# A scan in which each engine takes the steps of a round in a written order of its own

## What was changed

The three streams become more, and finer: side is parted into a (block r+1), e (block r-2) and p, a step is mostly one instruction or two, and `in_turn` takes the steps by a string written out for each of TensorE, ScalarE and VectorE. The instructions and their semaphores are the same; only their order in each queue differs. On ScalarE the copy of the first inverse level (`t.q0`) now stands ahead of the preparation's `a.exp` and `a.kp`; on VectorE `s.u0` and `t.w1` stand ahead of the steps that wait for `a.pp`, the six sums of `ada_w` (`x.0` to `x.5`) have new places, and `p.mod` stands ahead of `t.w2`; on TensorE the second low-rank product, the piece, the Gram products and the gate's product stand between other steps than before. GpSimd's queue is as it was.

```diff
--- before.py
+++ after.py
@@ -75,13 +75,23 @@
         return self.sem, b * self.n + self.place[name]
 
 
-def weave(*streams):
-
-    streams = [x for x in streams if x is not None]
-    while streams:
-        for x in list(streams):
-            if next(x, "end") == "end":
-                streams.remove(x)
+def in_turn(order, **streams):
+
+    for step in order.split():
+        stream = streams.get(step.split(".")[0])
+        if stream is not None:
+            next(stream, None)
+    for stream in streams.values():
+        assert stream is None or next(stream, "end") == "end"
+
+
+TENSOR_ORDER = """s.u0 a.z t.w0 a.a a.n s.t0 t.eye t.q0 t.w1 s.y0 a.v a.piece t.q1 s.u1 t.w2 s.t1 t.q2 s.y1 t.w3 s.u2
+    a.bt t.q3 s.t2 a.g01 s.y2 t.w4 a.g23 s.u3 t.q4 a.g a.bb t.w5 s.t3 a.bv t.q5 s.y3"""
+SCALAR_ORDER = """a.kk s.r0 a.sq a.sig e.sq a.a a.ln a.pp t.q0 a.exp s.r1 a.kp t.q1 e.ln t.q2 e.exp a.bt0 s.r2 a.bt1
+    w.first t.q3 t.q4 s.r3 a.uv t.q5 s.y w.second"""
+VECTOR_ORDER = """t.w0 a.cum a.max t.t0 s.u0 x.0 t.w1 s.stt0 a.dm s.sd0 a.dc x.1 t.t1 s.st0 a.ar x.2 a.kkn p.mod t.w2 s.u1 a.ar1
+    t.t2 s.sd1 a.bk1 a.bk t.w3 e.nrm s.st1 e.add a.bo0 s.u2 a.bo1 t.t3 a.g01 s.sd2 t.w4 a.g23 t.t4 x.3 e.out t.w5
+    s.u3 a.bo x.4 x.5"""
 
 
 class Gemm:
@@ -918,6 +928,8 @@
                         mm = pe.matmul(bank[:, i * T:(i + 1) * T], W2[:, i * P:(i + 1) * P], TH[:, :], start=True,
                                        stop=True)
                     mm.then_inc(aP.sem, 1)
+                yield
+                if b is not None:
                     bank = take("a", b, "a")
                     for i in range(2):
                         mm = pe.matmul(bank[:, i * T:(i + 1) * T], A2[:, i * P:(i + 1) * P], AL[:, :], start=True,
@@ -941,7 +953,6 @@
                                        start=True, stop=True)
                     mm.then_inc(s_adamm, 1)
                 yield
-                yield
                 if b is not None:
                     pe.wait_ge(*aV(b, "bk"))
                     for gg in range(2):
@@ -949,9 +960,10 @@
                         for m in range(4):
                             mm = pe.transpose(bank[:, m * P:(m + 1) * P], BK[:, 4 * gg + m, :], ident)
                         mm.then_inc(aP.sem, 1)
-                    yield
-                    pe.wait_ge(*aV(b, "ar0"))
-                    for gg in range(2):
+                yield
+                for gg in range(2):
+                    if b is not None:
+                        pe.wait_ge(*aV(b, "ar0"))
                         bank = [take("a", b, f"g{2 * gg + h}") for h in range(2)]
                         for m in range(4):
                             for h in range(2):
@@ -1264,9 +1280,9 @@
             walk_to(end_r)
             barrier(pe, tally)
             pe.wait_ge(s_m64, 16)
-            weave(side(-1))
+            in_turn(TENSOR_ORDER, a=side(-1))
             for r in range(10):
-                weave(stage_t(r) if r < 8 else None, stage_s(r - 1) if 0 < r < 9 else None, side(r))
+                in_turn(TENSOR_ORDER, t=stage_t(r) if r < 8 else None, s=stage_s(r - 1) if 0 < r < 9 else None, a=side(r))
             at[0] = end_s
             barrier(pe, tally)
             lim = g_p.end
...
+            def side(b):
+                s, j0 = sets[b % 3], 2 * b
+                BKT, UV = s["BKT"], s["UV"]
+                if b:
+                    act.wait_ge(*aV(b - 1, "bo1"))
+                for i in range(2):
+                    a = act.activation(b2(kk)[:, i, :], K[:, j0 + i, :], ACT.Copy, scale=vec("rwkv_k_k", j0 + i, 1))
+                a.then_inc(aA.sem, 1)
+                yield
+                act.wait_ge(*aA(b, "kk"))
+                act.activation(kp[:, :], kk[:, :], ACT.Square).then_inc(aA.sem, 1)
+                yield
+                act.wait_ge(*aP(b, "z"))
+                for i in range(2):
+                    a = act.activation(b2(sig)[:, i, :], a_bank(b, "z")[:, i * T:(i + 1) * T], ACT.Sigmoid,
+                                       bias=vec("rwkv_w0", j0 + i, 1))
+                a.then_inc(aA.sem, 1)
+                yield
+                act.wait_ge(*aP(b, "a"))
+                for i in range(2):
+                    a = act.activation(b2(a_)[:, i, :], a_bank(b, "a")[:, i * T:(i + 1) * T], ACT.Sigmoid,
+                                       bias=vec("rwkv_a0", j0 + i, 1))
+                a.then_inc(aA.sem, 1)
+                yield
+                act.wait_ge(*aV(b, "max"))
+                act.activation(kp[:, :], kp[:, :], ACT.Ln).then_inc(aA.sem, 1)
+                yield
+                act.activation(pp[:, :], cum[:, :], ACT.Exp, scale=-KAPPA).then_inc(aA.sem, 1)
+                yield
+                act.wait_ge(*aG(b, "pm"))
+                act.activation(pm[:, :], pm[:, :], ACT.Exp, scale=-KAPPA).then_inc(aA.sem, 1)
+                act.activation(cum[:, :], cum[:, :], ACT.Exp, scale=KAPPA).then_inc(aA.sem, 1)
+                act.wait_ge(*aA(b, "lg"))
+                act.activation(sig[:, :], kp[:, :], ACT.Exp, scale=-0.5).then_inc(aA.sem, 1)
+                yield
+                act.wait_ge(*aA(b, "rs"))
+                for i in range(2):
+                    a = act.activation(b2(kp)[:, i, :], b2(a_)[:, i, :], ACT.Identity,
+                                       scale=vec("rwkv_k_a", j0 + i, 1), bias=OMKA[:, j0 + i:j0 + i + 1])
+                a.then_inc(aA.sem, 1)
+                yield
+                if b > 2:
+                    act.wait_ge(*sP(b - 3, "y3"))
+                for gg in range(2):
+                    act.wait_ge(*aP(b, f"bt{gg}"))
+                    act.activation(BKT[:, 4 * gg:4 * gg + 4, :], b4(a_bank(b, f"bt{gg}")),
+                                   ACT.Copy).then_inc(aA.sem, 1)
                     yield
-                    yield
-                    yield
-                    bvv = b4(a_bank(b, "bv"))
-                    act.wait_ge(*aP(b, "bv"))
-                    act.activation(UV[0:64, :, 0, :], bvv[0:64], ACT.Copy)
-                    act.activation(UV[64:128, :, 1, :], bvv[64:128], ACT.Copy).then_inc(aA.sem, 1)
+                bvv = b4(a_bank(b, "bv"))
+                act.wait_ge(*aP(b, "bv"))
+                act.activation(UV[0:64, :, 0, :], bvv[0:64], ACT.Copy)
+                act.activation(UV[64:128, :, 1, :], bvv[64:128], ACT.Copy).then_inc(aA.sem, 1)
+                yield
+
+            def side_end(e):
+                act.wait_ge(*sA(e, "y1"))
+                act.activation(Y2, Y1s[e % 2], ACT.Square).then_inc(zA.sem, 1)
+                yield
+                act.wait_ge(*zP(e, "v"))
+                act.activation(Y2, e_bank(e, "v")[:, :], ACT.Ln, scale=1.0 / 64, bias=cst("eps_head")).then_inc(
+                    zA.sem, 1)
+                yield
+                act.wait_ge(*zA(e, "lg"))
+                act.activation(Y2, Y2, ACT.Exp, scale=-0.5).then_inc(zA.sem, 1)
                 yield
 
             def stage_t(b):
                 for lv in range(6):
-                    yield
-                    yield
                     act.wait_ge(*tP(b, f"q{lv}"))
                     if lv == 0 and b > 1:
                         act.wait_ge(*sP(b - 2, "y3"))
                     act.activation(two4(QSS[b % 2]), pair_all(pair_q), ACT.Copy).then_inc(tA.sem, 1)
-                yield
+                    yield
 
             def stage_s(b):
                 for c in range(4):
                     w0 = 0 if c % 2 == 0 else 64
                     w1 = w0 + 64
-                    yield
                     act.wait_ge(*sP(b, f"u{c}"))
                     act.activation(RS[w0:w1, :, :], U_BANK[w0:w1, 0:256].rearrange(
                         "p (m n) -> p m n", m=4), ACT.Copy).then_inc(sA.sem, 1)
-                    yield
                     yield
                 act.wait_ge(*sP(b, "y3"))
...
@@ -1705,20 +1715,19 @@
             gemm(g_k, g_v.end, evac_to(to_k), mix_hook("v"), evac_first=(3,))
             gemm(g_v, g_v.end, evac_to(to_v))
             barrier(act, tally)
-            weave(side(-1))
+            in_turn(SCALAR_ORDER, a=side(0))
 
             def first_weights():
-                for _ in range(8):
-                    yield
                 act.wait_ge(*sP(5, "y3"))
                 walk(g_o.first)
-                for _ in range(3):
-                    yield
+                yield
                 walk(g_o.first + 1)
+                yield
 
             for r in range(10):
-                weave(stage_t(r) if r < 8 else None, stage_s(r - 1) if 0 < r < 9 else None, side(r),
-                      first_weights() if r == 8 else None)
+                in_turn(SCALAR_ORDER, t=stage_t(r) if r < 8 else None, s=stage_s(r - 1) if 0 < r < 9 else None,
+                        a=side(r + 1) if r < 7 else None, e=side_end(r - 2) if r > 1 else None,
+                        w=first_weights() if r == 8 else None)
             barrier(act, tally)
             lim = g_p.end
             for j in range(ND):
...
```

(179 more changed lines are left out.)

69 lines of the change are left out of this document (removed).

## The computation

```python
w = -jax.nn.softplus(-(w0 + jnp.tanh(xw @ w1) @ w2)) - 0.5
decay = jnp.exp(-jnp.exp(w.astype(jnp.float32)))
a = jax.nn.sigmoid(a0 + (xa @ a1) @ a2)
g = jax.nn.sigmoid(xg @ g1) @ g2
...
kk = heads(k * k_k)
kk = kk * lax.rsqrt(jnp.maximum(jnp.sum(kk * kk, axis=-1, keepdims=True), 1e-24))
k = k * (1 + (a - 1) * k_a)
y = _rwkv7_scan(rh, heads(decay), kh, vh, -kk, kk * ah)
# the scan's step, for every token t:
#   sa = state @ a_t
#   state = state * w_t + sa (x) b_t + v_t (x) k_t
#   y_t = state @ r_t
mean = jnp.mean(y, axis=-1, keepdims=True)
var = jnp.mean(jnp.square(y - mean), axis=-1, keepdims=True)
y = (y - mean) * lax.rsqrt(var + GN_EPS) * ln_w + ln_b
y = y + jnp.sum(rh * kh * r_k, axis=-1, keepdims=True) * vh
y = y.reshape(bsz, seq, d) * g
return y @ w_o, v_first
```

## The kernel as it stood

| | before |
|---|---|
| median of 3 runs | 2807.52 us (2805.21 to 2812.05) |
| the profiled execution's own time | 2809.54 us |
| its span in the profile | 2807.7 us |
| PE busy over the span | 2652.0 us (94%) |
| DVE busy | 1708.4 us (61%) |
| ACT busy | 1275.8 us (45%) |
| first matmul of the scan (line 918) | 413.1 us |
| ending of the last block (line 1512, stage s copied out) | 794.7 us |

### Profiler output for the unedited kernel

How to read it: one execution, slowest core, us unless ns; L and a number is a source line. 1 busy time by engine, 2 the same in 40 slices (tenths; PEclk the granted TensorE clock), 3 DMA queues, 4 the chain that set the end, 5 groups by cost and what they waited for, 6 DMA issues and landing times.

```text
span 2807.7 us, 57074 instructions
## 1 busy us (share of the span) xinstructions
PE 2652.0 (94%) x25582; PEld 2518.3 (90%) x25582; DVE 1708.4 (61%) x1872; ACT 1275.8 (45%) x1549; POOL 173.1 (6%) x167
## 2 busy tenths in 40 slices
PE   6999996888889999999999989999989999999997
PEld 1499985767779999999999989999989999999997
DVE  3786645766665767666756565567466555464554
ACT  1244434454345654355345554556453333343333
POOL 0121001111001000000000010000120000000001
PEclk9999997999989999999999999999999999999999
DMA  9867751222266366865766535442446565665652
GB/s 372 293 239 242 246 185 54 85 85 88 70 231 223 123 204 221 279 194 189 286 205 195 192 127 189 159 150 84 164 129 201 193 190 198 195 195 192 191 192 87
DMA packets 289268, 514.89 MB, mean 183 GB/s; under 512 B 10096, under 2 KB 122736, under 8 KB 288896
## 3 DMA queue, kind: packets, MB, share of 16 engines
q1 hardware_dynamic: 286016, 500.21, 53.1%
q0 software_dynamic: 2576, 7.96, 0.9%
q10 hardware_dynamic: 432, 3.07, 0.3%
HBM read 508.98 MB, written 2.10 MB: 182 GB/s over the span
## 4 chain that ended last, share of the span: by engine, by line
PE 87%; DVE 5%; ACT 3%; issue 2%; DMA 2%; POOL 0%; DVEq 0%; SPq 0%; ACTq 0%
PE ps L857 49%; PE ps L867 24%; DMA RAWa<-in_ada_w 2%; PE ps L993 1%; PE ps L746 1%; PE ps L814 1%; PE ps L1009 1%; PE ps L776 1%; PE ps L1165 1%; PE ps L1015 1%; PE ps L1042 1%; PE ps L969 1%; DVE ACCs L1825 0%; PE ps L1073 0%; PE ps L1038 0%
## 5 line engine op out<-in xcount | busy, mean ns | idle before, releaser
L857 PE MATMUL ps<-XB,WHb 128*128 128x256 f32 x4608 | 630.9, 281 | 19.0 <-issue 10.5
L857 PEld LDWEIGHTS ps<-XB,WHb 128*128 128x128 f32 x4608 | 575.7, 190 | 25.2 <-issue 18.9
L1842 DVE TENSOR_TENSOR WLb<-RAWb,WHb 128x2048 fp32r<-128x2048 f32 (+1 forms) x196 | 427.7, 2197 | 239.8 <-ACT WHb L1313 239.6
L1842 DVE TENSOR_TENSOR WLd<-RAWd,WHd 128x2048 fp32r<-128x2048 f32 x144 | 329.6, 2291 | 291.0 <-ACT WHd L1313 291.0
L1313 ACT ACTIVATE WHb<-RAWb 128x2048 fp32r<-128x2048 f32 (+1 forms) x196 | 357.9, 1838 | 297.0 <-PE ps L867 253.4
L1313 ACT ACTIVATE WHd<-RAWd 128x2048 fp32r<-128x2048 f32 x144 | 276.0, 1918 | 365.0 <-PE ps L867 365.0
L857 PE MATMUL ps<-XD,WHd 128*128 128x256 f32 x2560 | 346.4, 279 | 7.3 <-issue 6.1
L867 PE MATMUL ps<-XB,WLb 128*128 128x256 f32 x2304 | 351.0, 278 | 0.0
L857 PEld LDWEIGHTS ps<-XD,WHd 128*128 128x128 f32 x2560 | 318.1, 189 | 8.9 <-issue 6.7
L867 PEld LDWEIGHTS ps<-XB,WLb 128*128 128x128 f32 x2304 | 304.1, 189 | 0.0
L857 PE MATMUL ps<-FB,WHd 128*128 128x256 f32 x2048 | 272.2, 277 | 0.0
(11 more groups left out here) (332 smaller groups left out, 3279.7 us busy)
## 6 DMA issues: line engine op xcount, KB each, us to landing
RAWb<-in_ffn_w_in SPq DMA_DIRECT2D x168, 512.0 KB, 5.0
RAWd<-in_w_up SPq DMA_DIRECT2D x64, 1024.0 KB, 5.5
RAWd<-in_w_down SPq DMA_DIRECT2D x64, 1024.0 KB, 5.1
RAWa<-in_ada_w SPq DMA_DIRECT2D x48, 1024.0 KB, 7.2
RAWa<-in_rwkv_w_rkv SPq DMA_DIRECT2D x48, 1024.0 KB, 5.3
RAWb<-in_ffn_w_out SPq DMA_DIRECT2D x36, 1024.0 KB, 5.5
RAWs<-in_ada_w SPq DMA_DIRECT2D x24, 1024.0 KB, 5.0
RAWb<-in_ada_w SPq DMA_DIRECT2D x24, 1024.0 KB, 6.9
```

Of the source, the lines that this page charges most:

```text
L857: pe.matmul(banks[tile_bank[i]][:, z:z + cut], WH[tag][:, w, o:o + P], acts(k)[:, x:x + cut], start=first, stop=False, skip_group_check=True)
L1842: dve.tensor_tensor(WL[tag][:, n % WN, 0:size], RAW[tag][:, slot, 0:size], WH[tag][:, n % WN, 0:size].bitcast(F32), ALU.subtract).then_inc ...
```

## A guess before measuring

TensorE's work, near 35 us of a 42.8 us scan round, was taken as the floor, with some 7 us of hand-overs. Gains of 30 + 6 + 5 - 5 = 36 us gave 2772 us, between 2754 and 2793 us 8 times in 10.

## Measured

Change in run time: -1.4%.

The changed kernel takes 2767.62 us (median of 4 runs, 2765.89 to 2769.57), the kernel before 2806.36 us beside it (4 runs). The ratio is 0.9859, with a 95% interval of 0.9846 to 0.9872: 38.7 us less.

What follows compares the result with a forecast made beforehand.

Steps and rivals of the forecast that it cites:

- TensorE's own work is the floor: In a scan round of 42.8 us, TensorE's own work is a floor near 35 us; some 7 us are hand-overs.
- The waits for ScalarE's copy of the inverse and for VectorE's u: TensorE's waits in the scan, 21.4 us for the copy and 8.7 us for u, counted as gone: 30 us.
- The wait for the triangular factor: TensorE's wait in the scan for the update of the triangular factor, 11.4 us, listed but not counted as gone.
- The piece: VectorE stops for TensorE in rounds with a piece, 14.8 us in three rounds; 6 us counted as gained.
- The steadier clock: TensorE runs slower for a while behind its waits in the scan; a steadier clock gives about 5 us.
- A new wait of 5 us for the third level's mask: In the scan the mask now stands behind two sums and the key's product; 5 us set against the gain.
- What follows the scan only starts earlier: Behind the scan nothing else changes, so the whole 36 us gain is on the path.
- The other side: VectorE's fixed order holds inverse steps behind the recurrence's, each round 2 to 3 us longer, about 2828 us; slower 0.04.

## Review

### Why the prediction was right, and where its reasons were not

The forecast was 2772 us (2754 to 2793), faster with 0.91; measured were 2767.62 us, against 2806.36 us before.

**The main cause.** In a round of the scan TensorE's own work is about 35 us, and before the change it waited some 7 us for ScalarE and VectorE, which had the step that it needed standing in their queues behind steps of another stream. The written orders took most of these waits away: in four rounds TensorE's idle time fell from 27.9 to 8.9 us. Its busy time fell too, from 148.6 to 140.4 us at unchanged work, with the granted clock from between 0.89 and 1.00, by round, to 1.00 in all four.

The second half of a round gives nothing by itself: with the old first half and the new second half on all three engines the kernel took 2807.3 us, as before. Nor did one move in the old orders: with ScalarE's copy alone ahead of the exponentials it took 2813.6 us, with the head of TensorE's round (its first eight steps) alone in the new order 2805.9 us. Putting back a part of the changed kernel cost more: with only ScalarE's order old it took 2782.3 us, with only the head of TensorE's round old 2786.7 us, and with only VectorE's three products of the preparation ahead of the third level's mask again (VectorE's step t.w2, which TensorE's step t.q2 needs) 2806.4 us. Those three losses, 14, 18 and 37 us, add up to more than the 39 us gained, since an old part beside new ones makes waits that the kernel before did not have (with the old head 14.0 us in all for the first triangular factor): the parts do not have prices of their own.

**Point by point.**

- *TensorE's own work is the floor, the hand-overs the gain.* Right: a plain round went from 42.8 to 37.1 us, with TensorE busy 34.7.
- *The waits for ScalarE's copy of the inverse and for VectorE's u, 30 us in seven rounds, go, since the written orders put the copy ahead of the exponentials and u ahead of a sum.* Right in size: they went to 0 and 2.1 us. The reason holds in part for the copy: with ScalarE's order alone put back its wait was there again, 16.3 us over the seven rounds (2782.3 us). But it is not enough: moving the copy alone, in the old orders, made the kernel no faster (2813.6 us, ratio 1.0022), since the 2.5 us came back at a mask, the triangular factor and the next chunk's right side. For u the place on VectorE decided little of the time: with u and the first mask put back there in the changed kernel the wait for u was 5.9 us again, but the wait for a mask fell from 13.5 to 7.9 us, and the kernel took about 1 us more (2771.0 us). And with the head of TensorE's round alone in the new order, u still behind the sum, the wait for u fell to 1.5 us.
- *The wait for the triangular factor, 11.4 us, was not counted as gone.* Here the term was missed: it fell to 1.9 us.
- *The piece: 6 us in two full rounds.* About right: the rounds 3 and 6 gained 9.5 and 9.6 us, the plain rounds 4 and 5 between them 5.7 and 5.5, which makes 8 us for the piece in the two.
- *The steadier clock: 5 us.* Too small. Busy time fell by 8.2 us in four rounds alone, and by 12.6 us from the scan's first matmul to the first GEMM.
- *A new wait of 5 us for the third level's mask.* It came, somewhat larger: over the seven rounds that have it TensorE's wait for this mask went from 4.7 to 11.6 us (in a plain round from 1.0 to 1.6), and its waits for all masks from 8.1 to 13.8. A second one was not foreseen, 5.6 us for the sigmoid that empties the bank of the norm's product. It is the price of the early head: with the head alone in the new order it is 4.5 us, with the head alone put back 0.3.
- *What follows the scan only starts earlier.* Right from the first GEMM on. The hand-over to it lost 1.9 us, since ScalarE's split of a weight tile (1.90 us) now stands ahead of the last ending. With ScalarE's order put back it took 9.1 us, before 9.7, in the changed kernel 11.6.
- *The other side: the inverse's steps held behind the recurrence's, 2 to 3 us a round.* It did not happen in the changed kernel. Rounds grew when old and new orders were mixed, though at other steps: with VectorE's order alone put back one round took 60.8 us and the kernel 2916.2 us, and VectorE stood at the Gram products and the gate's product, with the inverse's steps behind them. With TensorE's order alone put back the kernel took 2861.6 us. Both are slower than the kernel before.

So the sum of 36 us came within 3 us of the gain because its errors offset, which is luck. By the profiled executions too little was counted for the factor's wait (9.5 us), the clock (7.6 more than the 5) and the piece (2), and nothing for the sigmoid (5.6), for what is left of the wait for u (2.1) and for the hand-over to the GEMM (1.9), which went against it. This is no full account: the terms overlap, and by them the scan would have gained some 3 us more than the 42.2 us of the profile.

**How the third mask came to matter so much.** In the old orders VectorE took three products of the preparation ahead of the third level's mask, and could afford to, since TensorE was late anyway (its wait for that mask was 1.0 us in a plain round). With the three products put back there in the changed kernel, the mask starts 4.1 us later in the round: about 2.8 us for the products themselves and 1.15 us for GpSimd, since the second needs a GpSimd product that needs ScalarE's a.kp, which the new order of ScalarE takes after the copy of the next chunk's right side. TensorE waits 5.7 us in place of 1.6, and the slower clock behind it takes 2.3 us more. What this place would cost under ScalarE's old order alone was not run.

**What stays open.** Whether the new first half would give its gain with the old second half, or on two engines without the third, was not run; with all of ScalarE's order old 25 of the 39 us were left, with TensorE's head old 21. And the round after the last inverse took 26.3 us in the changed kernel's profile against 22.6 before. That is the clock and not a wait: TensorE was idle 4.5 and 4.2 us in it, but busy 21.8 us at a granted clock of 0.68 against 18.4 us at 0.85. With u and the first mask put back, which leaves the order of that round as it is in the changed kernel, it took 22.1 us at 0.92. So this difference is not shown to be the order's.

The Trainium skill, "Advanced Engine Details and Errata", section "Sequencer and Instruction Queues", says that an instruction of an engine goes into its queue and waits there for its semaphores. The trace agrees: in the run with the three products ahead of the mask VectorE did nothing for 1.15 us in front of the product that GpSimd held, while the mask behind it had its input.

### What to carry to other kernels

When several streams share in-order queues, look for the step that the bottleneck waits for and ask what stands ahead of it in the other engine's queue and what that in turn waits for, through every engine of the chain. Move the whole chain, on all engines together, and test it as a whole: a single move can show nothing (the copy alone, 2813.6 us), though putting back the order that holds it costs 14 us, and an order that goes well with one set of queues can be far worse than the turn-by-turn order beside another (2916.2 and 2861.6 us against 2807.5). Keep steps that the bottleneck does not need yet, above all those that wait for a third engine, behind the step that it needs: three products ahead of one mask cost 37 us beside the new orders.

### What the runs showed of the hardware

A short wait of TensorE can cost more than its length, and need not: two equal ones went differently. Stretches of the kernel before, with the gap for the copy of the inverse in the first and what follows it in the second (granted clock third from the end), in one round:

```profile
619.60:622.10 2.50, 0.07 (x1) 0.00 (x0) 2.37 (x7) 2.45 (x6) 0.51 (x1) 1.00 0.00 0
622.10:626.00 3.90, 3.86 (x82) 3.71 (x84) 3.90 (x4) 3.86 (x5) 3.73 (x3) 0.56 0.19 30
```

The same steps one round later:

```profile
662.40:664.90 2.50, 0.06 (x1) 0.00 (x1) 2.36 (x7) 2.45 (x6) 0.52 (x1) 1.00 0.00 0
664.90:668.80 3.90, 3.35 (x108) 3.04 (x108) 3.90 (x4) 3.86 (x5) 3.72 (x4) 1.00 0.19 29
```

After the first idle 2.5 us TensorE went through 82 matmuls in 3.9 us at a granted clock of 0.56, most of it at the lower of its two levels (1.2 GHz, 0.50); after the second it stayed at 1.00 (2.4 GHz) and did 108 in 3.35 us of the same time. Of the five such gaps from 528 to 708 us three were followed at once by 0.56 and two by 1.00, so the length alone does not say what a gap costs. In the changed kernel the longest waits of the four rounds above are 1.5 to 1.6 us, and the granted clock is 1.00 in all four. The Trainium skill, "TensorE: Matmul & The Clock Gate", Part 1, gives the same two levels and says that the engine's recent activity chooses between them; the trace agrees with the levels, 0.50 and 1.00.
